# Turned convolution inputs: one 512-wide product for both parts of x, and PSUM halves added outside TensorE

### What is the reference?

```python
u = rms_norm(h, norm_mix_g[l])
z = u @ w_in[l]
qa, ka, va, qk_b, vb, ob, ib, fb, ga, gb = jnp.split(z, IN_SPLITS, axis=-1)
...
qk_b = jax.nn.silu(causal_depthwise_conv(qk_b, conv_w[l]))     # 1024 channels
qb, kb_ = jnp.split(qk_b, 2, axis=-1)
```

### Which lines change?

A narrow unit takes two banks, one for each group of 128 channels. In a bank the high weights meet x's high and low part in one product of 512 columns, and the low weights meet x's high part in a product of 256 columns that adds to the first half. ScalarE copies the second half from PSUM to one of two buffers (`low_sum`), VectorE adds the first half to it and then scales the sum into `cin`, for each group by itself. `cin_done` counts groups instead of units, and `tile_free`, which says what must be done before a bank is written again, counts eight narrow tiles instead of four.

```diff
@@ -128,7 +128,7 @@
 
 def tile_free(n):
 
-    return ("cin", n - 5) if 6 <= n < 10 else ("stream", n + 1 if n < 6 else n - 3)
+    return ("cin", n - 5) if 6 <= n < 14 else ("stream", n + 1 if n < 6 else n - 7)
 
 
 def turn_at(T, c):
@@ -319,6 +319,7 @@
             return v.rearrange("p (a r t) -> p a r t", a=2, r=RT)
 
         rbc0, gate_t = memT[:, 0, :], memT[0:16, 2, :]
+        low_sum = (memT[:, 3, :], memT[:, 2, :])
         rdg0 = memT[:, 1, :].rearrange("p (r c) -> p r c", r=RT)
         sil = pr[:, 0, :]
         hid = sc[:, 0, :]
@@ -381,7 +382,7 @@
         diag0_ready, rb0_ps, rb0_ready, gate_copied = sem("diag0_ready"), sem("rb0_ps"), sem("rb0_ready"), sem("gate_copied")
         wif_hi, wif_lo, diag_hi = sem("wif_hi"), sem("wif_lo"), sem("diag_hi")
         gate_ps, gate_act, gate_dve = sem("gate_ps"), sem("gate_act"), sem("gate_dve")
-        table_read = sem("table_read")
+        table_read, low_copied = sem("table_read"), sem("low_copied")
         lw_exp = sem("lw_exp")
         dve_chain, act_chain, pool_chain = sem("dve_chain"), sem("act_chain"), sem("pool_chain")
         rope_ready, qk_ps, qk_sb = sem("rope_ready"), sem("qk_ps"), sem("qk_sb")
@@ -863,6 +864,12 @@
                         evac(n0 + r, z1[:, r, s, :], r)
                 if u == 0:
                     act.wait_ge(rstd_ready, 2)
+                if QKB <= u < VB:
+                    j = u - QKB
+                    for n in range(2):
+                        if j > 0:
+                            act.wait_ge(cin_done, 2 * j + n - 1)
+                        act.activation(low_sum[n], ps[:, (6 + 2 * j + n) % 4, SEQ:2 * SEQ], ACT.Copy).then_inc(low_copied, 1)
                 if u == 2:
                     act.wait_ge(rb0_ps, 1)
                     act.activation(rbc0, ps[:, 6, 0:SEQ], ACT.Copy).then_inc(rb0_ready, 1)
@@ -1380,9 +1387,11 @@
 
                     j = u - QKB
                     dve.wait_ge(rb0_ready, 1)
-                    dve.wait_ge(unit_used, u + 1)
-                    dve.tensor_tensor(cin[:, 2 * j:2 * j + 2, :], halves(ps[:, (6 + j) % 4, :]),
-                                      rbc0.unsqueeze(1).to_broadcast([P, 2, SEQ]), ALU.mult).then_inc(cin_done, 1)
+                    for n in range(2):
+                        dve.wait_ge(low_copied, 2 * j + n + 1)
+                        link(dve.scalar_tensor_tensor(out=low_sum[n], in0=ps[:, (6 + 2 * j + n) % 4, 0:SEQ], scalar=1.0,
+                                                      in1=low_sum[n], op0=ALU.mult, op1=ALU.add))
+                        dve.tensor_tensor(cin[:, 2 * j + n, :], low_sum[n], rbc0, ALU.mult).then_inc(cin_done, 1)
                 if u == 0:
                     dve.wait_ge(rstd_ready, 2)
                     dve.wait_ge(bias_full, 48)
@@ -1462,7 +1471,7 @@
                     if k < 13:
                         lo(u + 3)
                     if 2 <= k < 6:
-                        dve.wait_ge(cin_done, k - 1)
+                        dve.wait_ge(cin_done, 2 * k - 2)
                         conv(2 * (k - 2))
                         conv(2 * (k - 2) + 1)
                 if u == 7:
@@ -1780,17 +1789,17 @@
                     ins = pe.transpose(ps[:, bank, P * n:P * n + P], hid[:, P * n:P * n + P], ident)
                 ins.then_inc(h_ps, 1)
 
-            def narrow(u, slot, bank, T=None, turned=None):
+            def narrow(u, slot, banks, free):
 
                 pe.wait_ge(lo_done, u + 1)
                 for n in range(2):
+                    if free[n]:
+                        pe.wait_ge(*free[n])
                     for k in range(KC):
-                        if T is not None and n == 0:
-                            pe.wait_ge(xlo_done, KC * T + k + 1)
-                        ins = three(ps[:, bank, 256 * n:256 * n + 256], w(slot, 256 * k + P * n, P), x(k),
-                                    k == 0, k == KC - 1)
-                    if n == 0 and turned is not None:
-                        item_turn(turned)
+                        hi, lo = w(slot, 256 * k + P * n, P)
+                        pe.matmul(ps[:, banks[n], :], hi, xx[:, k, :, :].rearrange("p a b -> p (a b)"),
+                                  start=k == 0, stop=False)
+                        ins = pe.matmul(ps[:, banks[n], 0:SEQ], lo, xhi[:, k, :], start=False, stop=k == KC - 1)
                 ins.then_inc(unit_used, 1)
 
             def wide(u, half, banks, free, turned=None):
@@ -2077,10 +2086,8 @@
 
                 turned = 8 if u == 17 else None
                 if QKB <= u < VB:
-                    if free(tiles):
-                        pe.wait_ge(*free(tiles))
-                    narrow(u, u % 3, tiles % 4, turned=turned)
-                    tiles += 1
+                    narrow(u, u % 3, (tiles % 4, (tiles + 1) % 4), (free(tiles), free(tiles + 1)))
+                    tiles += 2
                 else:
                     if u < 2:
                         wide_halves(u)
```

### What does the profiler show before the change?

The page is one execution under the profiler, slowest core; times in us unless marked ns, Lnnn a source line. Parts: engine busy times, 40 slices in busy tenths (PEclk is TensorE's granted clock), DMA queues, the critical chain, the costliest instruction groups (busy, mean ns, idle before and its releaser), DMA issues.

```text
span 1340.7 us, 17742 instructions
## 1 busy us (share of the span) xinstructions
PE 1335.0 (100%) x6445; PEld 1105.4 (82%) x6445; DVE 1070.0 (80%) x1882; ACT 706.3 (53%) x953; POOL 135.4 (10%) x158
## 2 busy tenths in 40 slices
PE   9999999999999999999999999999999999999999
PEld 8988888888888888887788888888888888888887
DVE  6995678778878877968678888888888788698777
ACT  6666446444464444577764444544445677644442
POOL 1352001020010000142010000100000432100000
PEclk9999999999999999999999999999999999999999
DMA  8744455675546555554346555465556442555562
GB/s 303 186 160 159 161 168 200 232 260 198 200 164 207 197 192 192 182 175 143 126 156 220 189 188 188 157 220 188 188 188 211 167 157 95 164 184 193 201 201 93
DMA packets 108817, 246.40 MB, mean 184 GB/s; under 512 B 5112, under 2 KB 9636, under 8 KB 108624
## 3 DMA queue, kind: packets, MB, share of 16 engines
q1 hardware_dynamic: 106576, 240.19, 52.7%
q0 software_dynamic: 1744, 4.70, 1.2%
q10 hardware_dynamic: 432, 0.66, 0.1%
HBM read 244.45 MB, written 1.07 MB: 183 GB/s over the span
## 4 chain that ended last, share of the span: by engine, by line
PE 97%; ACT 1%; DVE 1%; issue 0%; POOL 0%; DVEq 0%; ACTq 0%
PE ps L1765 27%; PE ps L1710 17%; PE ps L1712 16%; PE ps L1711 16%; PE ps L1770 14%; PE ps L1962 1%; PE ps L1736 1%; PE ps L2016 1%; PE ps L2000 1%; PE ps L2285 0%; DVE wlo L1568 0%; PE ps L2024 0%; PE ps L1927 0%; PE ps L2051 0%; PE ps L2057 0%
## 5 line engine op out<-in xcount | busy, mean ns | idle before, releaser
L1765 PE MATMUL ps<-whi,xx 128*128 128x512 f32 x1600 | 379.2, 389 | 0.0
L1765 PEld LDWEIGHTS ps<-whi,xx 128*128 128x128 f32 x1600 | 300.3, 188 | 62.3
L661 ACT ACTIVATE whi<-raw 128x2048 fp32r<-128x2048 f32 (+1 forms) x165 | 262.0, 1599 | 80.9 <-PE ps L1712 50.8
L1055 DVE TENSOR_TENSOR wlo<-raw,whi 128x2048 fp32r<-128x2048 f32 x105 | 239.9, 2288 | 49.1 <-ACT whi L661 48.3
L1257 DVE STREAM_TRANSPOSE sc<-sc 32x128 f32<-32x128 f32 x864 | 261.7, 303 | 12.9
L1060 DVE TENSOR_TENSOR wlo<-raw,whi 128x2048 fp32r<-128x2048 f32 x90 | 206.0, 2289 | 49.2 <-ACT whi L669 48.3
L669 ACT ACTIVATE whi<-raw 128x2048 fp32r<-128x2048 f32 x90 | 171.8, 1909 | 67.0 <-PE ps L1770 67.0
L1710 PE MATMUL ps<-whi,hhi 128*128 128x512 f32 (+1 forms) x506 | 198.2, 392 | 0.0
L1770 PE MATMUL ps<-wlo,xx 128*128 128x512 f32 x800 | 197.6, 389 | 0.0
L1712 PE MATMUL ps<-whi,hlo 128*128 128x512 f32 (+1 forms) x506 | 196.7, 389 | 0.0
L1711 PE MATMUL ps<-wlo,hhi 128*128 128x512 f32 (+1 forms) x506 | 196.5, 388 | 0.0
(11 more groups left out here) (293 smaller groups left out, 1196.7 us busy)
## 6 DMA issues: line engine op xcount, KB each, us to landing
raw<-in_ffn_gate_up SPq DMA_DIRECT2D x88, 1024.0 KB, 5.1
raw<-in_ffn_w_down SPq DMA_DIRECT2D x44, 1024.0 KB, 4.9
raw<-in_w_in SPq DMA_DIRECT2D x40, 1024.0 KB, 5.1
raw<-in_gate_up SPq DMA_DIRECT2D x22, 1024.0 KB, 5.1
raw<-in_w_out SPq DMA_DIRECT2D x12, 1024.0 KB, 4.9
raw<-in_w_down SPq DMA_DIRECT2D x11, 1024.0 KB, 5.0
raw<-in_w_mem_kv SPq DMA_DIRECT2D x4, 1024.0 KB, 5.2
raw<-in_w_proj_a SPq DMA_DIRECT2D x2, 1024.0 KB, 5.1
```

The source lines that it names most:

```text
L661: ins = act.activation(whi[:, slot, v], raw[:, slot, v], ACT.Copy)
L1055: dve.tensor_tensor(wlo[:, u % 3, v], raw[:, u % 3, v], whi[:, u % 3, v], ALU.subtract)\
L1765: pe.matmul(ps[:, banks[r], :], x(4 * half + k, P * r, P)[part], whi[:, slot, 512 * k:512 * k + 512], start=half == 0 and k == 0 and part ...
```

### How fast was the old version?

| | |
|---|---|
| median of 3 runs | 1342.9 us |
| profiled execution, its own time | 1342.51 us |
| its span in the trace | 1340.7 us |
| TensorE busy (share) | 1335.0 us (100%) |
| TensorE weight loads, overlapping | 1105.4 us (82%) |
| VectorE busy | 1070.0 us (80%) |
| ScalarE busy | 706.3 us (53%) |
| GpSimd busy | 135.4 us (10%) |
| chain that ended last | TensorE 97%, ScalarE 1%, VectorE 1% |
| granted TensorE clock | full in all 40 slices |

### What was expected?

The prediction took TensorE to bound the kernel everywhere; 1342.9 us plus bank stalls of 0.6 and 1.8 less 0.4 for the products gave 1344.9 us, between 1342.3 and 1347.4.

### What happened to the run time?

Run time stayed within half a per cent, up by 0.43%.

The kernel takes 1348.72 us (median of 6 runs, 1348.53 to 1350.15) against 1342.82 us before (6 runs): 1.0043 times as long, with a 95% interval of 1.0033 to 1.0053. It is 5.9 us slower, above the predicted range.

What follows compares the result with a forecast made beforehand.

Steps and rivals of the forecast that it cites:

- TensorE bounds the kernel everywhere: Whole kernel, changed stretch included: TensorE busy 1335.0 of 1340.7 us, so work taken from it or added waits land nearly in full.
- slack at the low parts of the weights: After the four narrow units: VectorE's later low weights still come some 3 us before use.
- way to slower: VectorE, 5 us behind after the four units, delays low weights or score tiles: 1347.3 us; slower by over 0.2%: chance 0.32.
- The two bank stalls: TensorE waits for reused banks: 0.6 us at the third narrow unit, 1.8 us at the unit after the four.
- VectorE's added time: Per narrow unit, one VectorE pass of 0.68 us becomes four of 256 columns, estimated 0.4 us each.
- The order on ScalarE: Third narrow unit: late VectorE delays ScalarE's sine and the rounding from 68.65 to 71.1 us; copy ends near 73.3.
- The gain of the products: Narrow units on TensorE: three 256-wide products become one 512-wide and one 256-wide, 64 instructions fewer, an estimated 0.4 us.

### Why was the prediction wrong: VectorE's lateness had no slack?

- **The main cause.** The change makes VectorE 5.4 us late (5.93 in the traces, of which 0.53 stood ahead of the change's first instruction), and that lateness is the loss of 5.9 us by the medians, to within the 0.5 us that the start-up of a trace varies. In the four units of weights that feed the convolution (the narrow units) each VectorE pass of 512 columns became four of 256 that also wait for ScalarE's copies. From there to the mLSTM VectorE works almost without a gap in program order, so nothing is regained: its pass over a tile of scores begins at 112.07 instead of 106.14 us, the SiLU at 115.29 instead of 109.35, the first mLSTM scores at 116.49 instead of 110.56. With the copies and passes alone, on the old products and banks, the kernel took 1349.71 us against 1343.01; with the new products and banks alone, without the copies and the addition, 1342.89 us.
- **"TensorE bounds the kernel everywhere": the step that failed.** TensorE was busy in nearly all of the time, but the prediction charged VectorE only for the banks that it frees and took the rest of its lateness as absorbed: TensorE's other waits stand in its sum at nothing. It looked for slack at the low parts of the weights, found some 3 us, and was right about those: no wait for them appears. VectorE's other consumers it named only in its way to slower (score tiles), or not at all (the SiLU), and it followed none of them. A pair of tiles of attention scores is written only when VectorE has read the pair ahead; before, the reading in question was over by 82.0 us and needed at 83.65, a slack of 1.7 us, and in the change TensorE waits 1.14 us there, at 87.99 us. And TensorE already waited 0.16 us for the SiLU before the change, behind VectorE's last scores: a slack of about nothing. In the change it waits 1.72 us for it.
- **The two bank stalls** were forecast at 0.6 and 1.8 us and measured 0.75 and 1.59 us. This part of the sum was right, and still it didn't set the end: with one tap of the convolution left out the same two stalls stood in the trace, while the waits for the pair of score tiles and for the SiLU were gone. At the full clock that kernel was 2.4 to 2.8 us slower than before: the stalls cost about what was forecast as long as VectorE isn't later than they are. Without any bank stall, with the passes alone on the old banks, the loss was whole (1349.71 us).
- **VectorE's added time** per unit was taken as four passes of 0.4 us against one of 0.68. In the trace four take 1.59 us to the next instruction (59.32 to 60.91) and the old one 0.60 (74.68 to 75.28), so 1.0 us a unit, as reckoned. The Trainium skill's page VectorE: DVE Perf Modes, section on the TRN2 errata, gives an fp32 pass over two tensors (`tensor_tensor`) a fixed part beside the part for its columns, (N + 151) / 0.96 ns, and says that it holds at 512 and 2048 columns; an estimate by it for 256 columns is 424 ns. The trace agrees: the scaling, such a pass, takes 0.42 to 0.43 us in seven of its eight instances and 0.61 in one.
- **The order on ScalarE** was foreseen for the third unit and does more. By the low parts of the weights, the lateness grows to 0.87, 2.81, 4.77 and 5.93 us from unit to unit (0.53 of each from the start-up), and VectorE idled 1.53 and 1.83 us where a copy stood behind a rounding of 1.90 us. With the two copies put ahead of that rounding, and all work kept, the kernel took 1346.35 us and the SiLU began 2.85 us earlier than in the change.
- **The gain of the products** was forecast as 0.4 us and is 0.5 us by the trace of the products alone; the forecast's own finer steps, 0.118 and 0.228 us, give 0.008 us for each of 64 groups of products, so 0.5 us too. It ends in the wait for the SiLU, 0.6 us there against 0.2 before, so none of it reaches the time.
- **The way to slower** that the prediction named, VectorE 5 us behind and late for score tiles, is what happened. It was priced at 1347.3 us because two more microseconds of stalls were guessed rather than followed through VectorE's program (and the 0.4 us of gain were left out of that sum, which gives 1346.9 us with them); in the trace its lateness of 5.9 us, start-up included, runs unbroken from 81.21 to 116.49 us. The Trainium skill's Perfetto Trace Analysis, section on optimization strategy, says that the most-contended engine can change between the regimes of a kernel. The trace agrees: TensorE is busy for 99% of the whole span, and in this stretch VectorE decides.

### What carries over to other kernels?

An engine that is busy 80% of the span can be full in one stretch: for that stretch, list everything that waits for it, not only the buffers that the change touches, and take what its lateness exceeds the smallest slack by as the price. A wait of 0.16 us that is already in the trace says that the chain it waits for has no slack left. Work that is handed from one engine to the next in program order costs its place in the queue too: here the place of two copies of 0.3 us behind a rounding of 1.9 us made up 2.8 of 5.4 us.

### What did the runs show of the hardware?

TensorE's granted clock fell to half behind a wait of under 2 us in two executions, and stayed full behind such waits in others. With the copies ahead of the rounding it fell after a wait of 1.76 us for the SiLU (us, then busy time of TensorE, its weight loads, VectorE, ScalarE and GpSimd, granted clock, DMA share, GB/s):

```profile
113.00:114.00 1.00, 0.36 (x3) 0.39 (x4) 0.00 (x0) 1.00 (x2) 1.00 (x2) 1.00 1.15 367
114.00:115.00 1.00, 1.00 (x11) 0.88 (x12) 0.51 (x4) 0.98 (x2) 0.72 (x1) 0.66 0.92 328
115.00:116.00 1.00, 1.00 (x10) 0.67 (x7) 0.00 (x0) 0.99 (x2) 0.00 (x0) 0.50 1.06 408
...
117.00:118.00 1.00, 1.00 (x4) 0.81 (x3) 0.00 (x0) 1.00 (x1) 0.00 (x0) 0.63 0.07 18
118.00:119.00 1.00, 1.00 (x6) 0.79 (x6) 0.35 (x1) 1.00 (x3) 0.00 (x0) 1.00 0.00 0
```

With one tap of the convolution less it fell with the 1.59 us for a bank. In the profiled execution of the change the clock stayed at full speed behind waits of 1.59 and 1.72 us, and in that of the passes alone behind 1.63, 1.75 and 1.83 us. The Trainium skill's TensorE: Matmul & The Clock Gate, section on what's actually happening, has a table of two states, 1.2 GHz and 2.4 GHz; the rows of 0.50 and 1.00 agree, and those between them are microseconds in which it changed. The half clock lasted some 3 us in each case and cost 1.5 and 1.6 us, by the same products in the change. It is no part of the loss of the change: its profiled execution shows none, and the four runs of six that show a mean granted clock of 1.0 took 1348.53 to 1348.72 us.
